# Exponentials kept in PSUM, statistics spread by TensorE, and three moves in the order of work, in a two-layer hybrid backbone kernel

**Trace summary.** How to read it: one execution, slowest core, us unless ns; L and a number is a source line. 1 busy time by engine, 2 the same in 40 slices (tenths; PEclk the granted TensorE clock), 3 DMA queues, 4 the chain that set the end, 5 groups by cost and what they waited for, 6 DMA issues and landing times.

```text
span 1372.3 us, 18462 instructions; the slowest of 8 cores (1364.2 to 1372.3 us)
## 1 busy us (share of the span) xinstructions
PE 1008.9 (74%) x5620; PEld 493.4 (36%) x5715; DVE 717.4 (52%) x1001; ACT 463.1 (34%) x758; POOL 519.6 (38%) x444
## 2 busy tenths in 40 slices
PE   0466888876166776686677656288888899999995
PEld 0233445443022332333333222144444444444442
DVE  4144356532365544644654479254555655555675
ACT  2111223222365555455455544122333411111222
POOL 0007745552456346336434355142223100000376
PEclk9888999988589997788788755599999999999998
DMA  9928678688552210211022044673222964441133
GB/s 173 247 76 141 120 130 135 105 164 189 119 148 64 37 25 16 48 19 25 26 40 41 16 73 107 131 207 123 93 77 24 256 105 50 53 53 17 51 149 122
DMA packets 102957, 130.16 MB, mean 95 GB/s; under 512 B 42088, under 2 KB 85608, under 8 KB 98768
## 3 DMA queue, kind: packets, MB, share of 16 engines
q0 software_dynamic: 36032, 48.21, 24.6%
q1 hardware_dynamic: 66832, 80.78, 20.1%
HBM read 141.79 MB, written 35.38 MB: 129 GB/s over the span
## 4 chain that ended last, share of the span: by engine, by line
PE 50%; DVE 15%; DMA 13%; issue 9%; ACT 7%; POOL 4%; SPq 1%; DVEq 1%; POOLq 0%; ACTq 0%
PE ps L646 11%; PE ps L699 11%; PE ps L395 6%; PE ps L486 4%; DMA arena<-wbr 4%; PE ps L519 4%; DMA arena<-ada 3%; PE ps L666 3%; DVE arena L1210 3%; DMA arena<-ltD 2%; POOL arena L1379 2%; PE ps L500 2%; DVE arena L1187 2%; PE ps L546 2%; ACT arena L823 1%
## 5 line engine op out<-in xcount | busy, mean ns | idle before, releaser
L646 PE MATMUL ps<-arena 128*128 128x512 bf16 x752 | 173.7, 387 | 20.7 <-DMA arena<-ltD 19.8
L699 PE MATMUL ps<-arena 128*128 128x512 bf16 x749 | 173.9, 383 | 4.5 <-DVE arena L1337 3.5
L1210 DVE SCALAR_TENSOR_TENSOR arena<-arena 128x512 bf16<-128x512 f32 x96 | 95.3, 1033 | 120.2 <-ACT arena L823 110.6
L395 PE MATMUL ps<-arena 128*128 128x512 bf16 x561 | 134.3, 394 | 29.9 <-DMA arena<-wbr 15.5
L1536 POOL TENSOR_TENSOR arena<-arena 128x1024 f32<-128x1024 f32 x24 | 56.3, 2347 | 194.8 <-ACT arena L918 194.8
L646 PEld LDWEIGHTS ps<-arena 128*128 128x128 bf16 x768 | 76.2, 100 | 117.0 <-issue 29.0
L486 PE MATMUL ps<-arena 128*128 128x512 bf16 x370 | 100.3, 425 | 16.2 <-DVE arena L1164 7.4
L1082 DVE SCALAR_TENSOR_TENSOR arena<-arena,ps 128x256 bf16<-128x256 f32 (+1 forms) x32 | 57.2, 1879 | 103.6 <-ACT arena L749 97.1
L1462 POOL TENSOR_TENSOR arena<-arena 128x512 bf16<-128x512 bf16 x48 | 56.9, 1185 | 137.3 <-PE ps L578 137.1
L699 PEld LDWEIGHTS ps<-arena 128*128 128x128 bf16 x768 | 73.2, 98 | 85.7 <-issue 7.5
L666 PE MATMUL ps<-arena 128*128 128x512 bf16 x375 | 87.2, 382 | 17.8 <-ACT arena L933 17.3
(11 more groups left out here) (190 smaller groups left out, 1748.5 us busy)
## 6 DMA issues: line engine op xcount, KB each, us to landing
arena<-ada POOLq DMA_DIRECT2D x12, 1024.0 KB, 13.3
arena<-xin SPq DMA_DIRECT2D x16, 512.0 KB, 14.2
arena<-wout POOLq DMA_DIRECT2D x8, 1024.0 KB, 13.0
arena<-wug POOLq DMA_DIRECT2D x16, 512.0 KB, 5.9
cD<-arena SPq DMA_DIRECT2D x8, 784.0 KB, 5.9
arena<-cD SPq DMA_DIRECT2D x8, 784.0 KB, 6.4
arena<-wbr POOLq DMA_DIRECT2D x8, 768.0 KB, 16.2
arena<-ltD SPq DMA_DIRECT2D x12, 512.0 KB, 5.3
```

The costliest lines, as they stand in the source:

```text
L395: m = e.matmul(b, w[:, k, j * 128:(j + 1) * 128], hT[:, k, tb * 512:(tb + 1) * 512], start=(k == 0), stop=(k == 7))
L646: m = e.matmul(b, V[:, c, kt, :] if L_ else ltt[c % 3][:, kt, :], w[:, k, :], start=(kt == 0), stop=(kt == 15))
L699: m = e.matmul(b, w[:, k, (1 - j) * 128:(2 - j) * 128], hT[:, k, tb * 512:(tb + 1) * 512], start=(k == 0), stop=(k == 7))
L1210: e.scalar_tensor_tensor(MT[d][i % 2], L[di].rearrange("p (r i) -> p r i", r=4), 1.0, CBm[d][:, q * 128:(q + 1) * 128].unsqueeze(1).broadc ...
```

**Old kernel.**

| what | value |
|---|---|
| median of 3 runs, slowest core | 1400.62 us (1376.72 to 1454.59) |
| the profiled execution's own time | 1374.15 us |
| its span on the slowest core (all eight) | 1372.3 us (1364.2 to 1372.3) |
| PE busy | 1008.9 us (74%) |
| DVE busy | 717.4 us (52%) |
| ACT busy | 463.1 us (34%) |
| POOL busy | 519.6 us (38%) |
| the chain that ended last | PE 50%, DVE 15%, DMA 13%, issue 9%, ACT 7%, POOL 4% |

**Task.**

```python
def ssd_chunked_scan(x, dt, a_neg, bm, cm, h0):
    ...
    acs = jnp.cumsum(dt * a_neg, axis=2)
    tril = jnp.tril(jnp.ones((A_CHUNK, A_CHUNK), dtype=bool))
    seg = acs[:, :, :, None] - acs[:, :, None, :]
    lmat = jnp.exp(jnp.where(tril[:, :, None, None], seg, -jnp.inf))
    xdt = x * dt[..., None]
    cb = jnp.einsum("bcign,bcjgn->bcijg", cm, bm)
    y_diag = jnp.einsum("bcijg,bcijgr,bcjgrp->bcigrp", cb, lmat, xdt)
    decay_end = jnp.exp(acs[:, :, -1:] - acs)
    chunk_states = jnp.einsum("bcjgn,bcjgr,bcjgrp->bcgrpn", bm, decay_end, xdt)
    ...

def conformer_conv_mixer(pb, p):
    val, glu_gate, gate = jnp.split(pb, 3, axis=-1)
    u = val * jax.nn.sigmoid(glu_gate)
    u = depthwise_conv(u, p["b_conv_w"], p["b_conv_b"], B_CONV // 2, B_CONV // 2)
    u = jax.nn.silu(layer_norm(u, p["b_ln_g"], p["b_ln_b"]))
    return u * jax.nn.silu(gate)

def even_layer(x, cond, h0f, h0b, p):
    shift, scale, gate = adaln(cond, p["ada_w"], p["ada_b"])
    h = x * (1 + scale) + shift
    proj = h @ p["w_in"]
    ya, hf, hb = ssd_mixer(proj[..., :A_IN], h0f, h0b, p)
    yb = conformer_conv_mixer(proj[..., A_IN:], p)
    y = jnp.concatenate([ya, yb], axis=-1) @ p["w_out"]
    x = layer_norm(ALPHA * x + gate * y, p["ln_g"], p["ln_b"])
    return x, hf, hb
```

**Modification.** There are five parts. The exponentials of the scan stay in their PSUM bank, where VectorE reads them, and the SBUF tiles for them are gone; the bank is free only when VectorE has read it. The LayerNorm statistics are spread over the partitions by 16 matmuls per core instead of a trip through DRAM, the eighth adaLN block is worked out one step later, and the gating of the branch's tiles starts one step later on ScalarE. The rounding of the convolved pairs moves from GpSimd to ScalarE. The product of a chunk's state on TensorE moves behind that chunk step's output product, and VectorE's second state update of a step to the start of the next step. At the start, the input tiles from the fifth on wait for the first branch weights instead of the third adaLN block, and the third branch weights wait for the tenth input tile. Hunks on buffer addresses and loops that only follow suit are left out.

```diff
@@ -467,7 +466,7 @@
                     if ct >= LAG:
                         for pair in ((0,), (1,), (2, 3))[tb]:
                             convolve(ct - LAG, pair)
-                if ct >= 2:
+                if 2 <= ct < 9:
                     ada(*ADA[ct - 2])
                 if ct == 2:
                     tables_dt()
@@ -477,6 +476,17 @@
                 elif ct == 6:
                     tables_rows()
             sums(31)
+
+            def spread_stats():
+
+                e.wait_ge(*of("bnmr"))
+                for s in range(2):
+                    for i in range(4):
+                        b = bank(2 + i, "roots", i) if s == 0 else bank(6 + i % 2, "shifts", i)
+                        for j in range(2):
+                            q = 2 * i + j
+                            m = e.matmul(b[:, j * NC:(j + 1) * NC], P("ident", 16 * q, 16 * q + 1).broadcast_to([128, 128]), stat[:, s, :], start=(j == 0), stop=(j == 1))
+                        m.then_inc(*up("pe_conv", "roots" if s == 0 else "shifts", i))
             def raw(g, jt, tb):
@@ -592,17 +602,21 @@
                     block_squares((n - 7) // 12, (n - 7) % 12 // 4)
                 if 0 <= n < 48:
                     chunk_front(n)
-                for g, k in states_at(n)[0:1]:
-                    state(g, k)
                 if 0 <= n < 48:
                     chunk_carried(n)
                 if 1 <= n <= 48:
                     chunk_y(n - 1)
+                for g, k in states_at(n)[0:1]:
+                    state(g, k)
                 if 0 <= a < 4:
                     if st == 0:
                         raw(a, 0, 1)
                         raw(a, 0, 2)
+                        if a == 0:
+                            spread_stats()
                     elif st == 1:
+                        if a == 0:
+                            ada(1, 5, (0, 1))
                         raw(a, 1, 0)
                         raw(a, 1, 1)
                     elif st == 2:
@@ -720,7 +734,9 @@
                 if n >= 2:
                     e.wait_ge(*of("sums", n - 2))
                 e.wait_ge(*of("cv", n))
-                e.activation(cvq2[n % 2], cv2[(n // 4) % 2][:, (n % 4) * 2:(n % 4) * 2 + 2, :].rearrange("p g j -> p (g j)"), AF.Square).then_inc(*up("act_branch", "cvq", n))
+                src = cv2[(n // 4) % 2][:, (n % 4) * 2:(n % 4) * 2 + 2, :].rearrange("p g j -> p (g j)")
+                e.activation(cvb2[n % 2], src, AF.Copy).then_inc(*up("act_branch", "cvb", n))
+                e.activation(cvq2[n % 2], src, AF.Square).then_inc(*up("act_branch", "cvq", n))
             def tables_dt():
                 e.wait_ge(*of("aneg_in"))
@@ -773,8 +789,15 @@
                 elif ct == 6:
                     tables_rows()
+            def shifts():
+                for i in range(4):
+                    e.wait_ge(*of("shifts", i))
+                    e.activation(statB[:, 2 * i:2 * i + 2, :].rearrange("p q j -> p (q j)"), ps[bank_of[("shifts", i)]][:, 0:2 * NC], AF.Copy).then_inc(*up("act_branch", "read", ("shifts", i)))
+
             def branch_silu(ct):
                 e.wait_ge(*of("bnorm", ct))
+                if ct == 0:
+                    e.wait_ge(*of("gD", 1))
                 if ct:
                     e.wait_ge(*of("ubr", ct - 1))
                 cn = cv3[ct % 3]
@@ -818,9 +841,8 @@
                 g, i = n // 12, n % 12
                 for di, d in enumerate("fb"):
                     e.wait_ge(*of("ex", g, d, i))
-                    if n:
-                        e.wait_ge(*of("MT", (n - 1) // 12, d, (n - 1) % 12))
-                    e.activation(L[di], ps[bank_of[("ex", g, d, i)]], AF.Exp).then_inc(*up("act_scan", "read", ("ex", g, d, i)))
+                    b = ps[bank_of[("ex", g, d, i)]]
+                    e.activation(b, b, AF.Exp).then_inc(*up("act_scan", "L", g, d, i))
             def chunk_carried(n):
                 g, i = n // 12, n % 12
@@ -891,8 +915,8 @@
                     elif st == 7:
                         conv_silu(a, 2)
                         conv_silu(a, 3)
-                    if a == 0 and 2 <= st < 10:
-                        branch_silu(st - 2)
+                    if a == 0 and 3 <= st < 11:
+                        branch_silu(st - 3)
                 for g, k in copies_at(n):
                     hand_on(g, k)
                 if n >= 6 and n % 4 == 2:
@@ -1142,11 +1158,27 @@
             e.wait_ge(*of("brstd"))
             e.scalar_tensor_tensor(stat[:, 1, :], bmean, -1.0, stat[:, 0, :], ALU.mult, ALU.mult).then_inc(*up("dve_branch", "bnmr"))
+            def modulation1():
+
+                e.wait_ge(*of("read", ("ada", 1, 3)))
+                e.tensor_scalar(opsc[1], modT[1][:, 8:16, :], 1.0, None, ALU.add).then_inc(*up("dve_branch", "opsc1"))
+                e.wait_ge(*of("opsc1"))
+                e.tensor_tensor(shb1, opsc[1], P("lnb0T").unsqueeze(2).broadcast_to([128, 8, 2]), ALU.mult).then_inc(*up("dve_branch", "shb0"))
+                e.wait_ge(*of("shb0"))
+                e.tensor_tensor(shb1, shb1, modT[1][:, 0:8, :], ALU.add)
+                e.tensor_tensor(opsc[1], opsc[1], P("lng0T").unsqueeze(2).broadcast_to([128, 8, 2]), ALU.mult).then_inc(*up("dve_branch", "opsc", 1))
+
             def branch_scale(ct):
-                if ct == 0:
-                    e.wait_ge(*of("statB", 1))
                 e.wait_ge(*of("cvin", ct))
-                e.tensor_tensor(cv3[ct % 3], cv3[ct % 3], statB[:, 0], ALU.mult).then_inc(*up("dve_branch", "bmul", ct))
+                for i in range(4):
+                    if ct == 0:
+                        e.wait_ge(*of("roots", i))
+                    x = cv3[ct % 3][:, 2 * i:2 * i + 2, :]
+                    a = e.tensor_tensor(x, x, ps[2 + i][:, 0:2 * NC].rearrange("p (q j) -> p q j", q=2), ALU.mult)
+                a.then_inc(*up("dve_branch", "bmul", ct))
+                if ct == 7:
+                    for i in range(4):
+                        C.at[("read", ("roots", i))] = C.at[("bmul", ct)]
             def branch_gate(ct):
                 e.wait_ge(*of("bsilu", ct))
@@ -1204,11 +1236,12 @@
                     a.then_inc(*up("dve_scan", "read", ("cb", g, blk)))
                     e.wait_ge(*of("read", ("cb", g, blk)))
                 for di, d in enumerate("fb"):
-                    e.wait_ge(*of("read", ("ex", g, d, i)))
+                    e.wait_ge(*of("L", g, d, i))
                     if n >= 2:
                         e.wait_ge(*of("yd", (n - 2) // 12, (n - 2) % 12))
-                    e.scalar_tensor_tensor(MT[d][i % 2], L[di].rearrange("p (r i) -> p r i", r=4), 1.0,
+                    e.scalar_tensor_tensor(MT[d][i % 2], ps[bank_of[("ex", g, d, i)]].rearrange("p (r i) -> p r i", r=4), 1.0,
                                            CBm[d][:, q * 128:(q + 1) * 128].unsqueeze(1).broadcast_to([128, 4, 128]), ALU.min, ALU.mult).then_inc(*up("dve_scan", "MT", g, d, i))
+                    C.at[("read", ("ex", g, d, i))] = C.at[("MT", g, d, i)]
             def chunk_carried(n):
                 g, i = n // 12, n % 12
@@ -1255,14 +1290,15 @@
                     state(g, k)
                 if a == 0 and 1 <= st < 9:
                     branch_scale(st - 1)
+                if a == 0 and st == 1:
+                    ada(1, 5)
+                    modulation1()
                 if 0 <= a < 4 and st in (4, 5):
                     tokens(a, st - 4)
-                if a == 0 and 3 <= st < 11:
-                    branch_gate(st - 3)
+                if a == 0 and 4 <= st < 12:
+                    branch_gate(st - 4)
                 if 0 <= a < 4 and st == 8:
                     tokens(a, 2)
-                for g, k in states_at(n)[1:2]:
-                    state(g, k)
             block_out(3, 2)
@@ -1379,20 +1415,17 @@
                     e.tensor_tensor(T2[ct % 2][:, g, :].rearrange("p (w c) -> p w c", c=16), wtab[:, ct * 8 + g, :].unsqueeze(2).broadcast_to([128, 40, 16]),
                                     P("half16").unsqueeze(1).broadcast_to([128, 40, 16]), ALU.mult).then_inc(*up("pool_branch", "T", ct, g))
-            def round_pair(n):
-                if n >= 2:
-                    e.wait_ge(*of("sums", n - 2))
-                e.wait_ge(*of("cv", n))
-                e.tensor_copy(cvb2[n % 2], cv2[(n // 4) % 2][:, (n % 4) * 2:(n % 4) * 2 + 2, :].rearrange("p g j -> p (g j)")).then_inc(*up("pool_branch", "cvb", n))
-
             def branch_add(ct):
                 e.wait_ge(*of("bmul", ct))
-                e.tensor_tensor(cv3[ct % 3], cv3[ct % 3], statB[:, 1], ALU.add).then_inc(*up("pool_branch", "bnorm", ct))
+                if ct == 0:
+                    e.wait_ge(*of("read", ("shifts", 3)))
+                e.tensor_tensor(cv3[ct % 3], cv3[ct % 3], statB, ALU.add).then_inc(*up("pool_branch", "bnorm", ct))
             for i in range(4):
                 load(i)
             load(4)
             load(5)
+            e.wait_ge(*of("x", 9))
             load(6)
```

(63 more changed lines are left out.)

**Estimate beforehand.** Before the output projection the chain was taken to pass from engine to engine, with TensorE pacing the scan's projection-filled steps. Gains of 28 + 16 + 4 + 2 = 50 us from 1376.7 us gave 1327 us, range 1297 to 1362.

**After the run.** The edit saved 2.6% of the run time.

The changed kernel takes 1340.29 us (median of 4 runs, 1338.1 to 1342.85), 0.9737 of the time before, 95% interval [0.9717, 0.9756]: 2.6% or about 36 us less. The median of before beside it, 1388.67 us (1373.21 to 1454.59), holds runs in which part of the chip was disturbed; the ratios and the times counted, here and in the experiments, leave such runs out.

A forecast was written before the change was run, and what follows sets the result against it.

The forecast's parts named there:

- The scan: In the scan, VectorE's product with one source in PSUM saves 33 us of VectorE time over 96 operations; 16 us counted.
- the halving: In scan steps filled with projections TensorE sets the pace, so half of VectorE's 33 us was counted, 16 us.
- The statistics and the last adaLN load: Before the branch scaling, three transfers leave the path, ceiling 40.2 us; less 8 us matmuls and 4 us allowance, 28 us stay.
- The first wrong step: At 300 us TensorE was said to wait 15.3 us for the last adaLN weights, counted within the 40.2 us ceiling.
- The new limit: Allowance of 4 us, taken off the gain from the three transfers, for other work that becomes the limit.
- The start: Loading the first branch weights first starts TensorE earlier but delays later tiles; transfers' sum unchanged, so 4 us.
- The roundings: Roundings on ScalarE relieve GpSimd, whose taps the convolution waits for: 2 us.
- The rival: TensorE stops at the exponents' bank, 1 us in each of 48 steps; statistics' 28 us become ScalarE waits: about 1421 us, chance not separately named.

**Why the prediction was right, and which of its steps missed.**

The main cause of the measured 36 us is the scan: its 48 steps fell from 419.5 to 386.1 us. With the exponentials put back in SBUF the scan took 410.1 us and the profiled execution 1361.2 instead of 1339.0 us; with the old order of the state work the scan took 397.2 us.

- **The whole.** Forecast were 1327 us, 1297 to 1362, as 50 us less; measured were 1340.3 us and 36 us. Direction and range held. That the sum came so near is in part luck: the start and the scan together gave 30 us more than they were forecast, and the gating took 39 us for which the sum held 4.
- **The scan, forecast 16 us: measured 33 us.** The forecast priced VectorE's product 0.34 us quicker with one source in PSUM and counted half of that over the 96 products, because TensorE sets the pace. The price was right (1.033 us before, 0.685 us after), the halving too low: with the exponentials back in SBUF VectorE's products took 31.5 us more and the scan 24 us more. The other 11 us come from the order of the state product and update, which the forecast had no term for; the new order made TensorE wait less for VectorE's state update (30.3 against 37.3 us). TensorE was also granted a higher clock in the scan, 0.81 to 0.83 against 0.79, and was busy for 280 instead of 293 us; with the exponentials back in SBUF it was busy for 290 us at 0.79 to 0.81. So the higher clock comes with the change, but how much of the 33 us it makes no run separates.
- **Why the product is quicker.** It shows in the spread of its 96 times: 0.678 us at the least, 0.696 in the median and 4.148 at the most from SBUF, 0.677, 0.681 and 0.693 from PSUM. GpSimd's two most frequent operations of the scan also became quicker, 1191 to 1066 ns and 767 to 663 ns in the mean, and with the exponentials back in SBUF they took 1165 and 818 ns. That points to two engines that hold each other up; a source that is slower in itself would have raised the least time too. The Trainium skill's page "SBUF — State Buffer", section "Who interferes with whom", says that a VectorE instruction with two SBUF inputs contends with a GpSimd instruction that reads SBUF, since its second input comes through a shared read interface, and that one with at most one SBUF input, outside certain modes, does not. Both traces and the run with the exponentials back in SBUF (0.676, 0.790 and 4.157 us) agree; no run took GpSimd's work away to isolate it.
- **The statistics and the last adaLN load, forecast 28 us net: about 12 us ahead of the gating, and more than that given back in it.** The forecast took three transfers off the path, 40.2 us, and put back 8 us for the matmuls, which took 5.5 us, and 4 us for a new limit. The first wrong step is that TensorE waits 15.3 us for the adaLN weights. The load stood in the chain for 15.3 us, but TensorE was busy for 12.6 us of them and waited 0.3 us for it. With the load moved and the roundings left on GpSimd, the ten turns of the branch took 204.6 us, against 205.8 us before the change. From the last sum to the first scaling the changed kernel still needs 21.5 us, where it was 32.8 us, because the spreading stands behind projections whose weights take 22.1 us to load. With the statistics sent through DRAM again that wait was 41.9 us and the profiled execution 1357.0 us, 18 us more; 18 us of that wait passed before SyncE, which had other requests to issue, requested the first transfer.
- **The new limit, forecast 4 us: the gating took 39 us more.** The second wrong step is "I allow 4 us for other work that becomes the limit": the gating of the eight tiles grew by 39 us, from 72.3 to 111.5 us. The gate of a tile was moved one step later while there are only three tile buffers, and the scaling ahead of it on VectorE then waited 53.0 us for loads. With the scaling moved behind the gate, the same work took 78.2 us and the kernel 1317.2 us, 22 us less. The Trainium skill's page "PSUM — Partial Sum Buffer", section "Engine vs sequencer instructions", calls the queues of ScalarE, VectorE and GpSimd "strict FIFO". The trace agrees: gates started at 378.0, 390.3 and 403.0 us, each as the scaling ahead of it ended. From this order, the two step offsets and the count of buffers, the circle could have been read in the diff.
- **The start, forecast 4 us: measured 14 to 17 us.** The forecast said that the sum of transfers was the same, so little could be won. But the first stage waited 34.3 us for one load, the first branch weights, while tiles not needed yet came beside it. With the old order of the first loads put back the last transposes came 15.7 us later and the profiled execution took 1354.3 us, 15 us more.
- **The roundings, forecast 2 us: about 3 us.** With them back on GpSimd the ten turns took 9 us longer, but the time in two runs was 1342.6 and 1344.2 us.
- **The rival.** It was that TensorE would stop at the exponents' bank until VectorE had read it, and that the gating of the eight tiles would wait for ScalarE. The first did not come: TensorE waited 3.2 us in all for the bank. The second came in another form: the gating did turn into waits, but for tile loads behind VectorE's scaling and not because ScalarE was full (busy for 46.9 of 111 us). It cost what the statistics, the roundings and the start had brought.

**What to carry to other kernels.**

When a diff moves a step in a software pipeline, count the tiles between the instruction that takes a buffer's next content (here the scaling of tile t+3) and the last instruction of the older tile on the same engine (the gate of tile t). If that distance equals the number of buffers, the taker must stand behind the other in the engine's program, or the pipeline runs serially. Where VectorE and GpSimd work at the same time, look at the spread of an operation and not its mean: a tail of several times the minimum says that it is being held up, and one source in PSUM removed it here and made both engines quicker. Price a load's order by what waits for that load, not by the sum of transfers, and look at what the engine did beside it: a load can stand in the chain for 15.3 us while the engine waits 0.3 us.

**What the runs showed of the hardware.**

An exponential on ScalarE written back over its own PSUM bank took 579 ns in the mean for 128x512 against 596 ns into SBUF, so it costs ScalarE no time to keep it there. The sixteen fp32 matmuls of 196 columns whose stationary operand is one column broadcast to 128 stand in the trace as 32 instructions, which took 5.5 us together. The clock that TensorE is granted can differ between the cores of one execution. In the profiled executions with the old state order and with the scaling behind the gate, four cores had 0.83 to 0.84 in the ten turns, and with the old order of the first loads two had 0.83; they took 205 to 208 us, the other cores at 0.94 to 0.96 took 192 to 199 us with the same matmuls. The changed kernel's cores had 0.94 to 0.97. Differences of this size between single executions are not to be read as an effect of an edit elsewhere.
